# Compression's first products ahead of the value projections, and key weights laid by contraction step

## What was changed

- `compress()` (the 64 first products of the compression) goes ahead of the turned queries and of all values; it waits for its blocks (`s_blk`) instead of the values' copies. The copies of the keys (`s_k_out`) are waited for ahead of it.
- VectorE does the gelu before the window scores' biases, ScalarE its tanh before the values' copies.
- The first four key tiles lie by contraction step, are split in four quarters, and signal midway through the second half of the tokens that the first four steps are used; places 8 and 9 (now at 154 and 194 KB) then load. The fifth tile (kb) has buffers of its own and is split after the second norm.
- The three places under the value weights come into the stream's order after the compression's four blocks, not before them.

```diff
-    if _u == len(Q):
+    if _u == len(Q) + 2 * len(CW1["k"]):
         PLACE += [12, 13, 14]
...
-    k.kraw = at("k_w_raw", [P, KTS, DT, P], F32, 150)
-    k.klo = at("k_w_lo", [P, KTS, DT, P], F32R, 150)
-    k.khi = at("k_w_hi", [P, KTS, DT, P], F32R, 182)
+    k.kbraw, k.kblo = at("kb_w_raw", [P, DT, P], F32, 150), at("kb_w_lo", [P, DT, P], F32R, 150)
+    k.kbhi = at("kb_w_hi", [P, DT, P], F32R, 146)
+    k.kraw, k.klo = at("k_w_raw", [P, DT, WHOLE, P], F32, 154), at("k_w_lo", [P, DT, WHOLE, P], F32R, 154)
+    k.khi = [at(f"k_w_hi{h}", [P, DT // 2, WHOLE, P], F32R, kb) for h, kb in enumerate((194, 182))]
...
+        k_quarters = [(i // 2, slice(2 * i, 2 * i + 2), slice(i % 2 * 2, i % 2 * 2 + 2)) for i in range(DT // 2)]
...
                     elif j == 8:
-                        sp.wait_ge(s_k, 2)
-                    elif j == 9:
-                        sp.wait_ge(s_k, 4)
+                        sp.wait_ge(s_k, 1)
                     elif j == 10:
-                        sp.wait_ge(s_k, KTS)
+                        sp.wait_ge(s_k, 1 + WHOLE)
+                    elif j == 11:
+                        sp.wait_ge(s_k, 1 + KTS)
...
-                        for i in range(KTS):
-                            split_hi(k, act, k.khi[:, i], k.kraw[:, i], s_k_hi)
+                        for h, kts, here in k_quarters:
+                            split_hi(k, act, k.khi[h][:, here], k.kraw[:, kts], s_k_hi)
...
+                act.wait_ge(n2.s_sqmm, 2)
+                split_hi(k, act, k.kbhi[:, :], k.kbraw[:, :], s_k_hi)
...
-                values_out(0)
-                values_out(1)
                 act.wait_ge(s_qT, 1)
                 A.activation(k.qT[:, :, :, :].rearrange("p s m i -> p m s i"),
...
-                values_out(2)
-                values_out(3)
+                act.wait_ge(s_gx, 4)
+                A.activation(k.ge[:, 2], k.ge[:, 1], ACT.Tanh, scale=math.sqrt(2 / math.pi)).then_inc(s_th, 1)
+                for tt in range(QT):
+                    values_out(tt)
...
                 weigh("kw")
-                act.wait_ge(s_gx, 4)
-                A.activation(k.ge[:, 2], k.ge[:, 1], ACT.Tanh, scale=math.sqrt(2 / math.pi)).then_inc(s_th, 1)
                 pT_out("kw")
...
+                gelu()
                 biased("kw")
                 factor("kw")
-                gelu()
                 biased("ks")
...
-                    if kt == DT - 1 and j == 2 and cols.stop == T:
+                    released = (kt == DT // 2 - 1 and i == WHOLE - 1) or kt == DT - 1
+                    if released and j == 2 and cols.stop == T:
                         mm.then_inc(s_k, 1)
...
                 project(bank[7], Q, u_own)
-                pe.wait_ge(s_v_lo, 2)
-                token_values(0)
-                token_values(1)
                 pe.wait_ge(s_k_out, 3)
+                compress()
                 pe.wait_ge(s_q_out, 1)
                 for m in range(REP):
                     mm = nc.tensor.transpose(bank[6][:, m * P:(m + 1) * P], k.q[:, m * P:(m + 1) * P], k.idF[:, :])
                 mm.then_inc(s_qT, 1)
-                token_values(2)
-                token_values(3)
+                pe.wait_ge(s_v_lo, 2)
+                for tt in range(QT - 1):
+                    token_values(tt)
+                pe.wait_ge(s_gx, 1)
+                token_values(QT - 1)
...
                 def compress():
...
-                    pe.wait_ge(s_v_out, QT)
+                    pe.wait_ge(s_blk, 2)
...
                 scores("kw")
-                compress()
                 scores("ks")
                 turn("kw")
```

More of the change, by code:

```diff
@@ L80 @@
 KTS = len(K_TILES)
+WHOLE = KTS - 1
 CH = 512
@@ L261, in allocate @@
     k.slot = [at(f"stream_slot{j}", [P, SLOT], F32, kb)
-              for j, kb in enumerate((74, 82, 90, 98, 58, 66, 106, 114, 146, 154, 162, 194, 170, 178, 186, 206, 214, 130, 138))]
+              for j, kb in enumerate((74, 82, 90, 98, 58, 66, 106, 114, 154, 194, 162, 146, 170, 178, 186, 206, 214, 130, 138))]
     return k
@@ L575, in _ @@
                     if g == 3:
+                        sp.dma_start(k.kbraw[:, :, :], a.wkb).then_inc(s_kv_in, 16)
                         sp.dma_start(k.kraw[:, 0:2], a.wk[:, 0:2]).then_inc(s_kv_in, 16)
@@ L748, in _ @@
                     if g == GLAST - 1:
-                        act.wait_ge(s_kv_in, 48)
+                        act.wait_ge(s_kv_in, 64)
                         act.wait_ge(s_ada_used, len(ADA_ORDER))
-                        for i in range(KTS):
-                            split_hi(k, act, k.khi[:, i], k.kraw[:, i], s_k_hi)
+                        for h, kts, here in k_quarters:
+                            split_hi(k, act, k.khi[h][:, here], k.kraw[:, kts], s_k_hi)
                 dn_hi(GLAST)
@@ L770, in _ @@
                             square2(1, DT - 2 + t)
+                act.wait_ge(n2.s_sqmm, 2)
+                split_hi(k, act, k.kbhi[:, :], k.kbraw[:, :], s_k_hi)
                 act.wait_ge(s_ho, 1)
                 def keys_out(i, name):
-                    act.wait_ge(s_k, i + 1)
+                    act.wait_ge(s_k, i + 2)
                     width = T if name != "kb" else 2 * P
@@ L784, in values_out @@
                                  ACT.Copy).then_inc(s_v_out, 1)
-                act.wait_ge(s_k, 4)
+                act.wait_ge(s_k, 1 + WHOLE)
                 for h in range(2):
@@ L1051, in _ @@
                     if g == GLAST - 1:
-                        for i in range(KTS):
+                        for i, (h, kts, here) in enumerate(k_quarters):
                             dve.wait_ge(s_k_hi, i + 1)
-                            split_lo(V, k.klo[:, i], k.kraw[:, i], k.khi[:, i], s_k_lo)
+                            split_lo(V, k.klo[:, kts], k.kraw[:, kts], k.khi[h][:, here], s_k_lo)
                         dve.wait_ge(s_ada_used, len(ADA_ORDER))
@@ L1102, in _ @@
                 norm_low(k, n2, dve, V, DT - 1, 1)
+                dve.wait_ge(s_k_hi, len(k_quarters) + 1)
+                split_lo(V, k.kblo[:, :], k.kbraw[:, :], k.kbhi[:, :], s_k_lo)
                 dve.wait_ge(s_consts, 64)
@@ L1109, in _ @@
                 for c in range(2):
-                    dve.wait_ge(s_k, c + 1)
+                    dve.wait_ge(s_k, c + 2)
                     for g in range(KV):
@@ L1137, in gelu @@
                     wait_product(dve, CW1["v"][-1])
+                    dve.wait_ge(s_qT, 1)
                     V.tensor_copy(x, bank[5][:, 0:HID_C]).then_inc(s_gx, 1)
@@ L1430, in keys @@
                 def keys(i, kt, cols, terms=(0, 1, 2), start=0):
-                    products = split_terms(k.khi[:, i, kt], k.klo[:, i, kt], k.uh[:, kt, cols], k.ul[:, kt, cols])
+                    if i == WHOLE:
+                        hi, lo = k.kbhi[:, kt], k.kblo[:, kt]
+                    else:
+                        hi, lo = k.khi[kt // (DT // 2)][:, kt % (DT // 2), i], k.klo[:, kt, i]
+                    products = split_terms(hi, lo, k.uh[:, kt, cols], k.ul[:, kt, cols])
                     for j in terms:
@@ L1436, in keys @@
                                start=(kt == 0 and j == 0), stop=(kt == DT - 1 and j == 2))
-                    if kt == DT - 1 and j == 2 and cols.stop == T:
+                    released = (kt == DT // 2 - 1 and i == WHOLE - 1) or kt == DT - 1
+                    if released and j == 2 and cols.stop == T:
                         mm.then_inc(s_k, 1)
-                whole = KTS - 1
-                pe.wait_ge(s_k_lo, KTS)
+                pe.wait_ge(s_k_lo, len(k_quarters))
                 pe.wait_ge(s_bank, DT * GROUPS + DT - 2)
@@ L1449, in _ @@
                         pe.wait_ge(n2.s_uh, half * DT + kt + 1)
-                        for i in range(whole):
+                        for i in range(WHOLE):
                             keys(i, kt, cols, (0, 1), cols.start)
                         pe.wait_ge(n2.s_ul, half * DT + kt + 1)
-                        for i in range(whole):
+                        for i in range(WHOLE):
                             keys(i, kt, cols, (2,), cols.start)
@@ L1545, in compress @@
                                 mm.then_inc(s_used, 1)
+                u_own = [k.uo[:, kt] for kt in range(DT)]
+                pe.wait_ge(s_k_lo, len(k_quarters) + 1)
+                for kt in range(DT):
+                    keys(WHOLE, kt, slice(SWA0, T))
+                pe.wait_ge(s_uo, DT)
+                project(bank[7], Q, u_own)
+                pe.wait_ge(s_k_out, 3)
+                compress()
+                pe.wait_ge(s_q_out, 1)
+                for m in range(REP):
+                    mm = nc.tensor.transpose(bank[6][:, m * P:(m + 1) * P], k.q[:, m * P:(m + 1) * P], k.idF[:, :])
+                mm.then_inc(s_qT, 1)
+                pe.wait_ge(s_v_lo, 2)
[3 more added lines that the diff above has]
+                token_values(QT - 1)
+                pe.wait_ge(s_consts, 64)
+                for kt in range(DT):
```

(17 more changed lines are left out.)

## The computation

```python
h = h + FFN_RES * gt1 * swiglu(modulate(h, g_ffn1, sh1, sc1), w1_gate, w1_up, w1_down)
u = modulate(h, g_mix, sh2, sc2)                       # rms_norm, scale, shift
q_n, kv_c, kv_s, kv_w, g_n, q_s, kv_b, g_m = split_cols(u @ w_in, IN_SIZES)
# nsa attention: three branches on q_n
#   compressed: kc, vc = nsa_compress(k or v of kv_c, pos, w1, w2)
blocks = kraw[:, idx] + pos[None, None, :, None, :]    # 32 tokens, stride 16
kc = gelu(einsum('bnlgd,ldh->bngh', blocks, w1)) @ w2
#   selected (kv_s) and window (kv_w); their sum is weighted by sigmoid(g_n)
# sliding attention with sinks: q_s, kv_b
merged = sigmoid(gate_a) * (y_a @ w_up_a) + sigmoid(gate_b) * (y_b @ w_up_b)
h = h + gt2 * (merged @ w_out)
h = h + FFN_RES * gt3 * swiglu(modulate(h, g_ffn2, sh3, sc3), w2_gate, w2_up, w2_down)
return rms_norm(h, g_final)
```

## The kernel as it stood

| what (core 1, the slowest) | value |
|---|---|
| median of 3 runs | 565.09 us |
| profiled execution: its own time, span in the trace | 567.0 us, 565.1 us |
| cores' spans | 558.8 to 565.1 us |
| TensorE busy | 550.3 us (97%) |
| VectorE, ScalarE busy | 59%, 32% |
| DMA, 389 to 398 us | share 0.98, 294 GB/s |
| DMA, 402 to 412 us | share 0.02, 10 GB/s |
| DMA, 412 to 450 us | share 0.97, 303 GB/s |
| DMA, 450 to 458 us | share 1.00, 342 GB/s |
| DMA, 545 to 550 us | share 1.01, 329 GB/s |
| DMA, 556 to 565 us | share 0.09, 32 GB/s |
| last of the compression's blocks (L1127) starts | 417.36 us, for 0.17 us |
| first value product (L1463) starts | 420.86 us |

### Profiler output for the unedited kernel

How to read it: one execution, slowest core, us unless ns; L and a number is a source line. 1 busy time by engine, 2 the same in 40 slices (tenths; PEclk the granted TensorE clock), 3 DMA queues, 4 the chain that set the end, 5 groups by cost and what they waited for, 6 DMA issues and landing times.

```text
span 565.1 us, 7065 instructions; the slowest of 8 cores (558.8 to 565.1 us)
## 1 busy us (share of the span) xinstructions
PE 550.3 (97%) x2892; PEld 416.8 (74%) x2892; DVE 331.9 (59%) x522; ACT 180.4 (32%) x281; POOL 28.3 (5%) x52
## 2 busy tenths in 40 slices
PE   7899999999999999999999999999999999999994
PEld 5788888888888888888888888889969545543332
DVE  3899894798568576656757667486460750320003
ACT  4333621223222232312213235227532775211001
POOL 0211000000000000000000000004240000000000
PEclk9799999999999999999999999999999999999999
DMA  8999959566667959467372848634479999999993
GB/s 236 333 332 316 321 179 289 208 181 256 173 224 251 294 186 290 157 187 259 97 276 76 296 165 281 224 148 148 153 221 318 331 334 341 343 340 320 340 339 143
DMA packets 27827, 139.93 MB, mean 248 GB/s; under 512 B 3345, under 2 KB 3985, under 8 KB 17810
## 3 DMA queue, kind: packets, MB, share of 16 engines
q1 hardware_dynamic: 27360, 139.21, 74.1%
q10 hardware_dynamic: 434, 0.26, 0.2%
HBM read 139.19 MB, written 0.26 MB: 247 GB/s over the span
## 4 chain that ended last, share of the span: by engine, by line
PE 80%; issue 12%; DMA 3%; DVE 2%; ACT 1%; SPq 1%; POOLq 0%; POOL 0%; DVEq 0%
PE bank L1284 35%; PE bank L1303 18%; PE bank L1361 7%; PE bank L1470 5%; PE bank L1435 5%; DMA f_raw_first<-in_gu_first 3%; PE bank L1463 3%; PE bank L1321 2%; PE bank L1485 1%; PE bank L1406 1%; PE bank L1609 1%; PE bank L1563 1%; PE bank L1592 1%; DVE minus_max L1162 0%; DVE p_window L1158 0%
## 5 line engine op out<-in xcount | busy, mean ns | idle before, releaser
L1284 PE MATMUL bank<-u_hi,f_hi_gu 128*128 128x512 f32 x288 | 112.0, 389 | 0.0
L1284 PE MATMUL bank<-u_hi,f_lo_gu 128*128 128x512 f32 x288 | 112.0, 389 | 0.0
L1284 PE MATMUL bank<-u_lo,f_hi_gu 128*128 128x512 f32 x288 | 112.0, 389 | 0.0
L969 DVE SCALAR_TENSOR_TENSOR hT<-bank,gate,hT 128x512 f32<-128x512 f32 x80 | 57.4, 747 | 20.5 <-PE bank L1303 20.5
L1284 PEld LDWEIGHTS bank<-u_hi,f_hi_gu 128*128 128x128 f32 x288 | 54.1, 188 | 11.3
L1284 PEld LDWEIGHTS bank<-u_lo,f_hi_gu 128*128 128x128 f32 x288 | 54.1, 188 | 11.2
L1284 PEld LDWEIGHTS bank<-u_hi,f_lo_gu 128*128 128x128 f32 x288 | 54.1, 188 | 11.1
L1470 PE MATMUL bank<-stream_slot,u_own 128*64 128x512 f32 (+1 forms) x288 | 61.1, 571 | 0.7 <-DMA stream_slot<-in_stream 0.3
L1303 PE MATMUL bank<-f_hid_hi,f_hi_dn 128*128 128x512 f32 x144 | 56.1, 390 | 0.1
L1303 PE MATMUL bank<-f_hid_lo,f_hi_dn 128*128 128x512 f32 x144 | 56.0, 389 | 0.0
L1303 PE MATMUL bank<-f_hid_hi,f_lo_dn 128*128 128x512 f32 x144 | 56.0, 389 | 0.0
(11 more groups left out here) (262 smaller groups left out, 784.2 us busy)
## 6 DMA issues: line engine op xcount, KB each, us to landing
stream_slot<-in_stream SPq DMA_DIRECT2D x57, 1024.0 KB, 17.2
ada_ring<-in_w_ada SPq DMA_DIRECT2D x36, 512.0 KB, 11.5
ada_extra<-in_w_ada SPq DMA_DIRECT2D x36, 512.0 KB, 12.9
f_raw_gu<-in_gu SPq DMA_DIRECT2D x18, 1024.0 KB, 8.0
f_raw_dn<-in_dn SPq DMA_DIRECT2D x18, 512.0 KB, 6.3
f_raw_first<-in_gu_first SPq DMA_DIRECT2D x8, 512.0 KB, 16.9
hT<-in_xT SPq DMA_DIRECT2D x3, 512.0 KB, 5.7
k_w_raw<-in_wk SPq DMA_DIRECT2D x1, 1536.0 KB, 10.8
```

Source lines behind the costliest of these rows:

```text
L969: V.scalar_tensor_tensor(k.hT[:, m], bank[4 + m % 4][:, :], k.gate[:, 0, m:m + 1], k.hT[:, m], ALU.mult, ALU.add).then_inc(s_bank, 1)
L1284: mm = M(out, w, x, start=(kt == 0 and j == 0), stop=(kt == DT - 1 and j == 2))
```

## A guess before measuring

TensorE was taken as the limit until 438.6 us, then a chain on VectorE and ScalarE. The terms 7.06 - 0.31 - 2.7 gave +4.05 us, 569.1 us, stated as 569.0, between 566.0 and 571.5.

## On the chip

Change in run time: +0.53%.

The changed kernel takes 567.48 us (median of 8 runs), the kernel before, run beside it, 564.64 us: a ratio of 1.0053, with a 95% interval of 1.004 to 1.0066. So it is slower by about 2.8 us, 2.3 to 3.7 by the interval. The profiled execution took 567.15 us; its slowest core, 7, spans 565.3 us, and the eight cores lie between 564.0 and 565.3 us, where those of before lay between 558.8 and 565.1 us.

The account below looks back on a forecast made before the run.

Parts of the forecast that it names:

- Everything up to the window scores 7.06 us later: Ahead of the value projections, where TensorE has no gap: the moved compression products delay everything up to the window scores by 7.06 us.
- The chain under the softmax keeps its length less 0.31 us of tanh: Window scores to merge gates: the VectorE and ScalarE chain keeps its 11.26 us less 0.31; merge gates start 6.75 us later.
- The waits for stream weights, 2.7 us, vanish: Near the end: TensorE's own lateness gives the stream time, so waits of 1.6 + 1.1 = 2.7 us vanish.
- The two early stream places buy nothing: Weight stream: 2 MB load about 6 us early in idle DMA time, but end in a DMA gap before 458 us.
- the key layout costs nothing: Key weights: the smaller key splits lie off the path; no size was given.
- The sum: Whole kernel: 7.06 - 0.31 - 2.7 = +4.05 us, 569.1 us, stated as 569.0.
- The strongest way to the other side: Softmax: records overstate what compression hides, chain shrinks without gelu; about 562.1 us. Chance of faster by over 0.5%: 0.08.

## Looking back

### Why the prediction was right

The prediction was slower by 4.05 us, to 569.0 us (566.0 to 571.5); measured are 567.48 us beside 564.64 us for the kernel before, a ratio of 1.0053 (1.004 to 1.0066), some 2.8 us. The direction and the main cause were right. The size was 1.2 us too large, and one step, what happens to TensorE's clock under the softmax, was missed. The chance of 0.76 was for a time more than 0.5% longer: the median is just past that line, and the interval lies on both sides of it, so that much of the forecast is neither borne out nor refuted.

The main cause: the 64 first products of the compression cost TensorE nothing before, because they ran while VectorE and ScalarE did the softmax of the window scores. Ahead of the value projections they cost 6.91 us on the chain, and under the softmax TensorE waits 5.0 us with nothing to do, on every core. With the compression moved (and the gelu, the tanh and the order of the stream with it) but the key layout left as it was, the kernel took 567.35 us (ratio 1.0062, 1.0041 to 1.0082), the whole loss. With 24 value products put into the hole of the changed kernel, the wait fell to 0.6 us and the kernel took 562.74 us.

The stages of the profiled executions, each counted from its own start on the same core by TensorE's timeline, as means of the eight cores:

| us | before | after | change | forecast |
|---|---|---|---|---|
| query products to window scores | 22.80 | 29.62 | +6.82 | +7.06 |
| window scores to merge gates | 13.27 | 13.43 | +0.16 | -0.31 |
| merge gates to the end | 114.62 | 112.00 | -2.62 | -2.7 |

Point by point:

- **Everything up to the window scores 7.06 us later.** It is 6.82 us, the same on all cores to within 0.01: 22.80 us before, 29.62 us after.
- **The chain under the softmax keeps its length less 0.31 us of tanh.** The tanh did go: with the hole filled by value products the stage took 12.97 us on all eight cores, 13.27 less 0.30. In the changed kernel it took 12.96 and 12.97 us on two cores, but 13.34 to 13.81 on the other six. This step missed a cost. On the slowest core TensorE was granted a clock of 0.50 from 447 to 451 us, after its 5.0 us of idle time, and the selected scores took 3.78 us where they take 1.99 at full clock. That alone costs nothing, since ScalarE is still weighing the window probabilities (on core 7 until 451.5 us, while the scores end at 450.7): core 1 has it too (3.66 us) and is one of the two that took 12.97. The cost comes where the low clock lasts into the transposes behind the scores. From 450 to 451 us the clock was 0.82 on core 1 and still 0.50 on the slowest core, 7, where the selected scores started at the same time; the transposes took 2.10 us on core 1, 2.35 on core 7 and up to 2.84 on the others, against 2.07 before the change. 0.50 is 1.2 GHz, the lower of TensorE's two levels. The Trainium skill, "TensorE: Matmul & The Clock Gate", section "Part 1: The HAM clock gate (the "warmup" mystery)", has the array run at half rate, 1.2 GHz, when idle and at the full 2.4 GHz when busy. The trace agrees, with 0.50 behind the idle stretch and 1.00 on the slowest core again from 452 us.
- **The waits for stream weights, 2.7 us, vanish.** They did, on all eight cores. Before, they were 0.4 to 3.6 us per core, 2.2 in the mean, and merge gates to the end took 112.59 to 116.17 us; after, 111.95 to 112.05 on every core. The stage lost somewhat more than the listed waits, 0.2 us on a core with one wait and 0.6 on a core with four; what makes up this rest stays open. With the compression moved and nothing loaded early, no core waited for the stream either, so the early places are not what removed the waits.
- **The two early stream places buy nothing.** The DMA loads at a share of 0.94 from 404 to 410 us, and then stands at 0.01 from 453 to 457 us, because the merge gates free their places late. With the early release taken back the kernel took 568.16 us (1.005 to 1.0087 of the kernel before), not told apart from the changed one. With the key layout and the early places alone it took 563.66 us (0.9981 to 1.0006), and there much of the lead ended in a DMA gap from 430 to 434 us. The mean over the cores was 0.8 us shorter in that kernel (559.8 against 560.6 us), but the time, that of the slowest core, was not told apart from before. That the key layout costs nothing held as well.
- **The sum.** For the mean core it is 6.82 + 0.16 - 2.62 = 4.36 us beside the 4.05 forecast, and over many executions the mean over the cores rose by 4.2 us (560.6 to 564.8). But the kernel's time is that of its slowest core, and this rose by 2.8 only. The forecast took the waits of one core, 2.7 us, as those of the slowest. In the kernel before, the cores differ by what they wait for the stream; the change takes every core to the same 112.0 us, so that the slowest gains the most. Core 6 waited longest, 3.6 us, and its three stages changed by 6.83 + 0.45 - 4.18 = +3.10 us; core 2 waited 0.4 us, and its stages changed by 6.84 + 0.30 - 0.54 = +6.60 us. These are cores of one execution each, but they show why a slowest core, which is one with long waits, rises by some 3 us and the mean core by over 4. So the term that was mis-sized is the one for the waits: 2.7 us where the core that waited longest had 3.6, and 4.18 with what went along with them.
- **The core that the forecast was read from** was the slowest of its execution for another reason. Core 1 came to its query products at 413.8 us, where the other seven came at 409.1 to 411.2: its granted clock was 0.66 from 20 to 30 us, after 2.3 us of idle time, where the other seven idled 0.4 to 1.1 us and kept 1.00. That is why the two profiles' longest spans, 565.1 and 565.3 us, show almost no difference.
- **The strongest way to the other side**, that the records overstated what the compression products hid, did not come about: the products cost 6.91 us where they now stand, and the 5.0 us wait is the hidden time laid bare.

Left open: how much of the 562.74 us of the kernel with value products under the softmax is owed to the early places, as they were not taken back in it.

### What to carry to other kernels

The compression's products cost nothing while other engines did a softmax, and cost their full length once they stood in a stretch where TensorE was busy. So look for the hole that a moved piece leaves before you look at the place that it goes to, and move only if something else can fill it. A buffer freed early gave little here, since the next ones in its queue were not freed early as well and most of the lead ended in a gap of the DMA. Count a stage from a common event on the same core, and look at all cores: when the time is that of the slowest, a term that differs from core to core, as a wait does, has to be taken from the core where it is largest.

### What the runs showed of the hardware that was not expected

A single idle stretch of 5.0 us in the midst of busy work brought TensorE from a granted clock of 1.00 to 0.50 (from 447 to 451 us on the slowest core), and eight matmuls took 3.78 us instead of 1.99. How far the low clock then reaches into the work differs between the cores of one execution, though all had the same idle stretch: the sixteen transposes behind the scores took 2.10 and 2.12 us on two cores and 2.35 to 2.84 us on the other six. The stage from window scores to merge gates, 13.27 us before and 12.97 with the hole filled, took 12.96 to 13.81 us accordingly. With the compression moved and the key layout left alone it spread in the same way, from 12.96 to 14.05 us. With the wait cut to 0.6 us the clock stayed at 1.00 on every core from 436 to 452 us, and all took 12.97.
